# Grouping the score products of the maxima by type, and beginning two output tiles inside the attention

## What was changed

It alters the order of TensorE's instructions in the maxima and at the attention's end, and some instructions of ScalarE and VectorE around them. Per head, the fp32r products of all three key parts come first and the bf16 products behind them. The key sums come by a transpose in place of a product, one head earlier, so that none stands behind the halo; their copies on ScalarE take the sign and stand behind the four Silu pairs and a small Exp. The first head waits for one copy of keys fewer. The turning of the maxima stands ahead of the bias product of the first sample part. In the second pass, the first 4 products of output tile 0 stand ahead of the last batch's value products, those of tile 1 behind them and ahead of the last totals; the other 4 of both tiles follow the attention. VectorE's division of a pair of heads stands one step earlier, and ScalarE's exponential of the sample scores four steps later.

```diff
@@ -694,6 +694,17 @@
                     if k == GROUPS[g][1] - 1:
                         m.then_inc(acc_done, 1)
 
+            def out0_part(o, ks):
+
+                g = G_OUT0 + o
+                for k in ks:
+                    i = FIRST[g] + k
+                    if k == 0 or i % PT_ == 0:
+                        pe.wait_ge(w_in[slot(i // PT_)], 16 * loads(i // PT_))
+                    m = pe.matmul(PS[:, bank(g), 0:N0], weight(i), MIX0[:, k, :], start=k == 0, stop=k == KT - 1)
+                    if k == KT - 1:
+                        m.then_inc(acc_done, 1)
+
             def split_product(g, x, n, need=None, along=1):
 
 
@@ -796,19 +807,18 @@
                 base = (0, 3)[u % 2]
                 pe.wait_ge(kr_ready, u // 2 + 1)
                 for b, lo, hi in key_parts(NKEY):
-                    out = PS[:, base + b, 0:hi - lo]
-                    pe.matmul(out, QZR[:, u, :], KR[:, u // 2, lo:hi], start=True, stop=False)
-                    m = pe.matmul(out, NSELB[:, u, :], CB[:, lo:hi], start=False, stop=b > 0)
-                    if b == 0:
-                        m = pe.matmul(PS[:, base, 0:P], IDB[:], MQB[:], start=False, stop=True)
-                m.then_inc(mx_done, 1)
+                    pe.matmul(PS[:, base + b, 0:hi - lo], QZR[:, u, :], KR[:, u // 2, lo:hi], start=True, stop=False)
+                for b, lo, hi in key_parts(NKEY):
+                    pe.matmul(PS[:, base + b, 0:hi - lo], NSELB[:, u, :], CB[:, lo:hi], start=False, stop=b > 0)
+                pe.matmul(PS[:, base, 0:P], IDB[:], MQB[:], start=False, stop=True).then_inc(mx_done, 1)
 
             def halo_scores(u):
                 base, rows = (0, 3)[u % 2], NH * HP
                 for b, lo, hi in key_parts(NKEY):
+                    for c in range(HT):
+                        pe.matmul(PS[0:rows, base + b, 0:hi - lo], QBH[:, c, :], KR[:, c, lo:hi], start=c == 0, stop=False)
+                for b, lo, hi in key_parts(NKEY):
                     out = PS[0:rows, base + b, 0:hi - lo]
-                    for c in range(HT):
-                        pe.matmul(out, QBH[:, c, :], KR[:, c, lo:hi], start=c == 0, stop=False)
                     m = pe.matmul(out, NBDB[:], CB[:, lo:hi], start=False, stop=b == 1)
                     if b == 0:
                         m = pe.matmul(PS[0:rows, base, 0:2 * P], IDB[:, 0:rows], MHB[:, 0:2 * P], start=False, stop=True)
@@ -826,8 +836,8 @@
             def key_sums(u):
 
                 pe.wait_ge(c_ready, 1)
-                for s in (u - 1,) if u < NH else (u - 1, u):
-                    m = pe.matmul(PS[:, 6, s * NH:(s + 1) * NH], LFT[:, s * P:(s + 1) * P], const("nsel", NH), start=True, stop=True)
+                for s in (u,) if u < NH - 1 else (u, u + 1):
+                    m = pe.transpose(PS[:, 6, s * NH:(s + 1) * NH], LFT[:, s * P:(s + 1) * P], IDN[0:NH, 0:NH])
                 m.then_inc(ckt_done, 1)
 
             def sample_scores(u):
@@ -843,10 +853,10 @@
                     for c in range(HT):
                         k = KTP[:, :, c * PAGE:(c + 1) * PAGE] if b == 0 else KTR[:, c, MCOL:NKP]
                         pe.matmul(PS[32 * c:32 * (c + 1), base + b, 0:hi - lo], QBD[:, c, :], k, start=True, stop=False)
-                    m = pe.matmul(out, const("nbds"), CSP[:, lo:hi], start=False, stop=b == 0)
                     if b == 0:
                         maxima_turned()
-                    else:
+                    m = pe.matmul(out, const("nbds"), CSP[:, lo:hi], start=False, stop=b == 0)
+                    if b:
                         m = pe.matmul(out, IDN, const("ms"), start=False, stop=True)
                 m.then_inc(mx_done, 1)
 
@@ -854,15 +864,16 @@
             pe.wait_ge(qbd_ready, 2)
             pe.wait_ge(cst_bf, 7)
             pe.wait_ge(cb_ready, 2)
-            pe.wait_ge(k_taken, HT * NCK)
+            pe.wait_ge(k_taken, HT * NCK - 1)
             for u in range(NH + 1):
                 if u == 1:
+                    pe.wait_ge(k_taken, HT * NCK)
 
                     pe.wait_ge(lft_taken, 3)
                 if u >= 2:
                     pe.wait_ge(mx_ready, u - 1)
                 (own_scores if u < NH else halo_scores)(u)
-                if u:
+                if u < NH:
                     key_sums(u)
             sample_scores(NH + 1)
 
@@ -934,8 +945,9 @@
 
             per_pair = NSLOT // BATCH
             pe.wait_ge(rq_ready, 1)
-            for b in range(HT * per_pair + 1):
-                if b < HT * per_pair:
+            last = HT * per_pair
+            for b in range(last + 1):
+                if b < last:
                     biases(b)
                     scores(b)
                 if b == 2:
@@ -948,6 +960,13 @@
                     values(b - 1)
                 if b % per_pair == 1 and b > 1:
                     totals(b // per_pair - 1)
+                if b == last - 1:
+
+                    pe.wait_ge(conv_mixed, HT)
+                    pe.wait_ge(taken, G_Q + HT)
+                    pe.wait_ge(exp_done, BATCH * b)
+                    out0_part(0, range(HT))
+            out0_part(1, range(HT))
             totals(HT - 1)
 
             def first_stats(l):
@@ -967,7 +986,7 @@
 
             def summed(l, x, need=None):
                 g, n = NORMS[l]
-                for o in range(KT):
+                for o in range(0 if l else 2, KT):
                     (split_product if l % 2 and not NATIVE[l // 2] else product)(g + o, x, n, need if o == 0 else None)
                 first_stats(l)
                 if l == len(BEHIND):
@@ -994,14 +1013,14 @@
                     split_product(g + m, X2, n)
                 summed(2 * i + 1, H2, lambda k: pe.wait_ge(h_ready, NF * i + k + 1))
 
-            def out0_need(k):
-                if k == 0:
-                    pe.wait_ge(conv_mixed, HT)
-                if k >= HT:
-                    pe.wait_ge(att_ready, k - HT + 1)
-                    pe.wait_ge(satt_ready, 1)
-
-            summed(0, lambda k: MIX0[:, k, :], out0_need)
+            pe.wait_ge(att_ready, HT - 1)
+            pe.wait_ge(satt_ready, 1)
+            for o in range(2):
+                out0_part(o, range(HT, KT - 1))
+            pe.wait_ge(att_ready, HT)
+            for o in range(2):
+                out0_part(o, (KT - 1,))
+            summed(0, lambda k: MIX0[:, k, :])
             ffn(0, G_GU0, N0)
 
 
@@ -1119,15 +1138,15 @@
             act.activation(CSTAT[:, 1, :], CSTAT[:, 0, :], ACT.Sqrt, bias=EPS).then_inc(csd_ready, 1)
             keys(3, round_rest)
 
-            act.wait_ge(ckt_done, NH)
-            act.copy(CKT[:, 0:(NSLOT - 1) * NH], PS[:, 6, 0:(NSLOT - 1) * NH]).then_inc(ckt_ready, 1)
-            act.activation(CKT[:, (NSLOT - 1) * NH:], PS[:, 6, (NSLOT - 1) * NH:NSLOT * NH], ACT.Identity, bias=const("bigm")).then_inc(ckt_ready, 1)
-
             act.wait_ge(cnrm_ready, 1)
             for k in range(HT):
                 act.activation(MIX0[:, k, 0:PQ], CONV[:, k, 0:PQ], ACT.Silu, bias=prm(R_LAB + k), scale=prm(R_LAG + k))
                 act.activation(MIX0[:, k, PQ:], CONV[:, k, CO_S:], ACT.Silu, bias=prm(R_LAB + k), scale=prm(R_LAG + k)).then_inc(conv_mixed, 1)
 
+            act.activation(STAT[:, 2, 184:185], ONE[:, 0:1], ACT.Exp)
+            act.wait_ge(ckt_done, NH)
+            act.activation(CKT[:, 0:(NSLOT - 1) * NH], PS[:, 6, 0:(NSLOT - 1) * NH], ACT.Copy, scale=-1.0).then_inc(ckt_ready, 1)
+            act.activation(CKT[:, (NSLOT - 1) * NH:], PS[:, 6, (NSLOT - 1) * NH:NSLOT * NH], ACT.Identity, bias=const("bigm"), scale=-1.0).then_inc(ckt_ready, 1)
 
             for n in range(NSTEP):
                 act.wait_ge(st_done, n // BATCH + 1)
@@ -1140,7 +1159,7 @@
                     h = n % NSLOT * NH + n // NSLOT * 2 + e
                     m = act.activation(PT[:, n % (2 * BATCH), e, :], score(n, e, PQ), ACT.Exp, bias=CKT[:, h:h + 1])
                 m.then_inc(exp_done, 1)
-                if n == 1:
+                if n == 2 * BATCH - 1:
                     act.wait_ge(sneg_ready, 1)
                     act.activation(PSP[:], banks(6, P, (NPAGE + 1) * P), ACT.Exp, bias=MX[:, NMAX:NMAX + 1]).then_inc(sexp_done, 1)
 
@@ -1459,7 +1478,7 @@
                 if n == 2 * NSLOT + 1:
                     dve.wait_ge(sback_done, 1)
                     dve.tensor_copy(MIX0[:, HT:, PQ:], PS[:, 6, 0:HT * NQ].rearrange("p (c q) -> p c q", c=HT)).then_inc(satt_ready, 1)
-                if s == 2 * BATCH and p:
+                if s == 2 * BATCH - 1 and p:
                     attended(p - 1)
             attended(HT - 1)
 
```

## What the kernel has to compute

```python
def fox_attend(q, c_q, pos_q, k, v, c_k, pos_k):
    s = jnp.einsum('bqhd,bkhd->bhqk', q, k).astype(jnp.float32) * (HEAD_DIM_B ** -0.5)
    bias = jnp.transpose(c_q, (0, 2, 1))[:, :, :, None] - jnp.transpose(c_k, (0, 2, 1))[:, :, None, :]
    mask = pos_k[None, :] <= pos_q[:, None]
    s = jnp.where(mask[None, None], s + bias, -jnp.inf)
    p = jax.nn.softmax(s, axis=-1)
    return jnp.einsum('bhqk,bkhd->bqhd', p.astype(v.dtype), v)
...
mix_p = jnp.concatenate([conv_out, att.reshape(b, -1, ATT_B_CH)], axis=-1) @ w_out_even[i]
xp = layer_norm(DEEPNORM_ALPHA * xp + mix_p, ln_mix_g[layer], ln_mix_b[layer])
```

## Baseline

| | |
|---|---|
| time, three runs | 538.87, 559.38, 614.72 us (median 559.38) |
| the profiled execution | 539.15 us, its span 537.3 us (core 1, the slowest of 8; the others 532.0 to 536.3 us) |
| granted TensorE clock of the cores | 0.987 to 0.996 |
| TensorE products, weight loads | 513.9 us (96%), 495.7 us (92%) |
| VectorE, ScalarE, GpSimd | 270.5 us (50%), 198.5 us (37%), 105.4 us (20%) |
| mean busy share of the DMA engines, mean rate | 59.0% in the main queue, 201 GB/s |
| chain that ended last, by engine | PE 91%, DMA 4%, DVE 3%, ACT 1% |

### One profiled run, no edit

One profiled execution on the slowest core, in us unless ns is written; L12 is line 12 of the kernel. 1 busy time (PEld: TensorE's weight loads), 2 busy tenths in 40 slices (PEclk: granted clock), 3 DMA queues, 4 the chain that ended last, 5 costly groups with the idle time before them and its releaser, 6 DMA issues.

```text
span 537.3 us, 10590 instructions; the slowest of 8 cores (532.0 to 537.3 us)
## 1 busy us (share of the span) xinstructions
PE 513.9 (96%) x4349; PEld 495.7 (92%) x4349; DVE 270.5 (50%) x577; ACT 198.5 (37%) x457; POOL 105.4 (20%) x162
## 2 busy tenths in 40 slices
PE   3989999999998999999999999999999999999993
PEld 3979999999965769999999999999999999999993
DVE  0046889433864662699988856757616000000004
ACT  0035321214507672578888756520034000001002
POOL 4005888307350003600000002100030000000210
PEclk9999999999999998999999999999999999999997
DMA  8699020101281073677777766699896898885971
GB/s 245 229 302 324 8 83 15 69 0 32 74 272 71 1 237 109 228 258 270 246 274 264 247 226 243 226 307 305 274 298 230 292 304 276 297 273 206 155 245 43
DMA packets 17921, 108.23 MB, mean 201 GB/s; under 512 B 2700, under 2 KB 4092, under 8 KB 5712
## 3 DMA queue, kind: packets, MB, share of 16 engines
q1 hardware_dynamic: 16560, 104.45, 59.0%
q0 software_dynamic: 1312, 3.09, 2.0%
HBM read 106.04 MB, written 1.50 MB: 200 GB/s over the span
## 4 chain that ended last, share of the span: by engine, by line
PE 91%; DMA 4%; DVE 3%; ACT 1%; issue 1%; SPq 0%; ACTq 0%; DVEq 0%
PE PS L693 39%; PE PS L709 16%; PE PS L710 7%; PE PS L722 6%; PE PS L723 6%; PE PS L724 6%; DMA RINGW<-in_w_stream 2%; PE PS L890 2%; DMA XOWN<-in_x_own 2%; PE PS L902 2%; PE PS L800 1%; PE PS L875 1%; PE PS L801 1%; DVE Z L1554 1%; PE PS L830 1%
## 5 line engine op out<-in xcount | busy, mean ns | idle before, releaser
L1255 DVE TENSOR_TENSOR RINGL<-RINGW,WHI 128x1024 fp32r<-128x1024 f32 x61 | 73.7, 1222 | 16.2 <-ACT WHI L1152 16.2
L709 PE MATMUL PS<-X,WHI 128*128 128x302 f32 x320 | 80.8, 342 | 0.1
L710 PE MATMUL PS<-X,RINGL 128*128 128x152 f32 x320 | 75.0, 234 | 0.0
L693 PE MATMUL PS<-XA,RINGW 128*128 128x136 f32 x640 | 74.4, 278 | 0.0
L693 PEld LDWEIGHTS PS<-XA,RINGW 128*128 128x128 f32 x640 | 74.3, 189 | 0.0
L1152 ACT CAST WHI<-RINGW 128x1024 fp32r<-128x1024 f32 x62 | 63.8, 1045 | 0.0
L710 PEld LDWEIGHTS PS<-X,RINGL 128*128 128x128 f32 x320 | 61.3, 192 | 0.0
L709 PEld LDWEIGHTS PS<-X,WHI 128*128 128x128 f32 x320 | 60.3, 188 | 0.3 <-DVE X L1537 0.3
L709 PE MATMUL PS<-H,WHI 128*128 128x302 f32 x176 | 44.3, 342 | 0.0
L693 PE MATMUL PS<-XOWN,RINGW 128*128 128x181 f32 (+1 forms) x192 | 33.7, 343 | 10.6 <-DMA RINGW<-in_w_stream 10.1
L693 PEld LDWEIGHTS PS<-XOWN,RINGW 128*128 128x128 f32 x192 | 32.8, 216 | 11.3 <-DMA RINGW<-in_w_stream 7.6
(11 more groups left out here) (283 smaller groups left out, 1027.4 us busy)
## 6 DMA issues: line engine op xcount, KB each, us to landing
RINGW<-in_w_stream SPq DMA_DIRECT2D x88, 1024.0 KB, 5.8
XCARAW<-in_x_keys SPq DMA_DIRECT2D x2, 1064.0 KB, 9.0
XCBRAW<-in_x_keys SPq DMA_DIRECT2D x2, 1064.0 KB, 6.9
WKRAW<-in_w_k SPq DMA_DIRECT2D x2, 1024.0 KB, 16.7
WVRAW<-in_w_v SPq DMA_DIRECT2D x1, 1040.0 KB, 10.9
WVRAW<-in_w_v SPq DMA_DIRECT2D x2, 520.0 KB, 13.7
RINGW<-in_w_stream SPq DMA_DIRECT2D x2, 512.0 KB, 8.1
CST<-in_consts SPq DMA_DIRECT2D x1, 872.5 KB, 9.8
```

The lines of the kernel that those rows point to most:

```text
L693: m = pe.matmul(PS[:, bank(g), 0:n], weight(i), x(k), start=k == 0, stop=k == GROUPS[g][1] - 1)
L709: pe.matmul(PS[:, bank(g), 0:2 * n], WHI[:, no % HRING, i % HTL, :], x[:, k, 0:2 * n], start=k == 0, stop=False)
L710: m = pe.matmul(PS[:, bank(g), 0:n + n % 2], low_place(i // PT_)[:, i % PT_, :], x[:, k, 0:n + n % 2], start=False, stop=k == last)
L1255: return dve.tensor_tensor(out, raw, hi.bitcast(F32), ALU.subtract)
```

## Measured

New time over old: 0.9933, so faster.

The changed kernel takes 535.41 us in the median of 16 runs (533.13 at the least), the kernel before 538.81 us in the median of 16 runs beside them (536.26 at the least); the ratio is 0.9933 with a 95% interval of 0.9907 to 0.9959. By the ratio that is 3.6 us less (the medians differ by 3.4 us), where 7.9 us were forecast; the time lies above the forecast's 531.3 us and inside its range of 527.5 to 538.5 us.

What follows compares the result with a forecast made beforehand. TensorE was taken to set the end, waiting for short steps of other engines. Terms 2.4 + 0.7 + 1.5 + 0.4 + 3.4 = 8.4 us; 7.9 us off 539.15 us gave 531.3 us, range 527.5 to 538.5 us.

Steps and rivals of the forecast that it cites:

- TensorE falls to about 1.25 us a head: In the maxima, grouping types and the transpose make VectorE's reduction the limit: 0.3 us for each of 8 heads, 2.4 us.
- The first head's wait for the last key copy: At the start of the maxima, the first head's 0.73 us wait for the last key copy goes; 0.7 us in the sum.
- Behind the halo: After the halo's last product, moving key sums, ScalarE's copies and the sample's bias product turns the maxima sooner: 1.5 us gained.
- The second pass's beginning: At the start of the second pass, 0.4 us more gained.
- The attention's end: At last sums and first output tile, eight convolution products and earlier division fill waits for sums, division and exponentials: 3.4 us.
- What follows is a chain on TensorE that shifts as a whole: Behind the changed stretches, later work on TensorE shifts as a whole, so 7.9 us come off the profiled 539.15 us.
- The danger named: ScalarE's new order delays sample scores, some 2 us, hiding earlier gains, and the weight stream doesn't follow: time 541 us.

Runs made afterwards that it cites:

- the front of the change alone: Changes up to the second pass, with attention's end, output tiles and division as in the kernel before; no comparable time, halo to second pass 6.9 us.

## Review

### Why the gain was half of the forecast

The main cause: the slowest core sets the time, and on the slowest cores the maxima gave nothing, because VectorE begins its first reductions there up to 2.2 us late while GpSimd issues its requests beside them. The profiled execution's slowest core of before and that of after differ by 4.7 us: 3.2 us from the second pass's beginning through the attention's end, 1.1 us behind the halo, 0.9 us ahead of the first head, and minus 0.5 us in the heads (12.4 us before, 12.9 after); the stretches ahead and behind add up to 0.1 us. Against the 8.4 us of the forecast's terms, 2.9 us are missing in the heads, and 1.95 us of these are the late starts (12.89 us, where four cores took 10.94). In the 13 executions of the changed kernel with all cores at full clock the slowest core is always one of cores 0 to 3; their slowest has a median span of 533.5 us, that of cores 4 to 7 529.1 us. In 9 such executions of the kernel before, 8 of them taken beside later runs, the two medians are 537.7 and 536.6 us. For all of these but the two profiled executions only the spans are known, so that the late starts as the reason there are inferred.

- "TensorE falls to about 1.25 us a head, so that VectorE's reduction becomes the limit at about 1.3 us: 2.4 us" for 8 heads. This is the step that failed. On an undisturbed core heads come every 1.37 us and TensorE remains the limit; the stretch falls from 12.4 to 10.9 us, 1.4 us. On cores 0 to 3 VectorE begins its reductions late, which the forecast had nowhere, and the stretch takes 11.4 to 14.6 us; of the 14.6 us about 1.7 us are TensorE at half clock behind the longest of these waits. With all of GpSimd's requests but one gather moved away from the heads, all six cores at full clock took 10.9 us; with the weight stream moved away instead, cores 0 to 3 still took 12.8 to 14.6 us.
- Why the head was mis-sized: the forecast took 0.35 us off TensorE's 1.60 us a head for the grouping by type and the transpose together, without saying how much each brings; 0.23 us came. With the grouping alone a head's scores took 1.21 us in place of 1.28. Before, a bf16 product's start lies some 0.33 us behind that of a 512-column fp32r product, which looks like a price of the change of type; but an fp32r product's record started 0.04 us behind that of a 512-column bf16 product, before that one's 0.22 us were over, so that part of the distance is overlap. The larger part of a head's 0.23 us comes from the key sums: the transpose has one record and takes 0.15 us where the product had two, 0.32 us.
- The first head's wait for the last key copy, 0.7 us: about as forecast, 0.9 us on most cores (104.2 to 103.3 us for the stretch ahead of it).
- Behind the halo, 1.5 us forecast: 1.1 us came. The maxima are turned 1.6 us sooner, about as forecast (its 3.25 us counted from the key sums' start; from the start of the halo's last product it is 3.4 us, and now 1.8), but the sample's products, which the change puts behind the turning, keep TensorE busy for 1.9 us, until 0.5 us after VectorE has made the row. The forecast followed VectorE's chain alone.
- The second pass's beginning, 0.4 us forecast: 0.2 us with the front of the change alone. The wait for ScalarE mostly changes its place, from the first value products to the turning of the sample's weights (0.5 us before, 0.4 us after).
- The attention's end, 3.4 us forecast: the slowest core gained 3.2 us with the second pass's beginning in it, but not for the reason given, so that the match in size is luck. Of the 3.9 us that the first output tile took on the slowest core before (3.8 us counted from the totals' end), 1.7 us were read as waiting for the last division; they were TensorE at half clock, 0.50 granted from 202.9 to 206.3 us, behind the 1.2 us wait for the last sums. On the five cores whose clock held, the stretch from the second pass's first product to the sums fell from 50.2 to 48.6 us, 1.6 us; on the three whose clock fell, by 3.2 us. With the attention's end alone changed, all 8 cores took 48.8 us and no clock fell there, 1.4 us under the cores that had kept theirs. The early division alone gave 0.8 us of that, and the eight moved products are left with the rest. By the Trainium skill (TensorE: Matmul & The Clock Gate, "Part 1: The HAM clock gate") the throttled clock is the resting state and activity releases it; this case's rows are in keeping with it, the clock at 0.50 shortly behind the wait of 1.2 us on three cores and nowhere at that place in the changed kernel, though five cores with the same wait kept theirs.
- "What follows is a chain on TensorE that shifts as a whole": nearly. From the sums to the end it is 316.8 to 316.9 us on all cores before, 316.8 to 317.4 us after, and 317.4 us on the slowest core.
- The danger named, that ScalarE's new order of its work holds up the sample scores: it did not come. TensorE begins them 0.13 us behind the start of the halo's last product (162.57 and 162.70 us).

What the runs leave open: why the late starts fall on cores 0 to 3 in the traces of the changed kernel, of its front alone and of the late weight stream, and on cores 5, 6 and 7 in the trace of before. Whether GpSimd's requests or the transfers that they start make VectorE late was not separated either. And since no time of the kernel with GpSimd's requests moved away can be compared, what the late starts cost the 8-core time is read from the stretches. In the one trace of it that moved nearly all of them ahead, three of six cores waited 1.3 to 1.8 us for the weight stream further on, so that the 1.95 us would not all have come back there.

### What to carry to other kernels

Before a gain per core is put into the sum, look at the same stretch on all cores: the slowest core of the run after need not be that of before, and a stretch that falls into two groups of cores (50.2 and 51.9 us here) has a second cause in it. Where products seem to wait behind a stall, read the granted clock of that window first. And when a stage is made to start earlier, see what the other engines do beside its new place: here GpSimd's requests lie beside the first two reductions in both kernels, and the late starts made the heads longer by 0.7 to 1.0 us on three cores before, and after by 0.5 to 2.1 us on three cores and by 3.7 us, half clock included, on a fourth.

### What the runs showed of the hardware that was not expected

- VectorE's tensor_reduce of a PSUM tile (1.24 us) began 0.3 to 2.2 us late beside GpSimd's DMA requests on 19 of 40 full-clock cores, over the six kernels that have them there; with the requests elsewhere, no second reduction was late on 10 of 10 cores. Late or on time, the reduction itself took 1.24 us.
- Two VectorE tensor_scalars on 8 partitions took 3.94 us beside two GpSimd tensor_tensors, and 0.70 us without them. The Trainium skill (SBUF — State Buffer, "Who interferes with whom") has it that VectorE in a two-port mode and GpSimd block each other fully, tensor_scalar among the operations that can enter such a mode; the rows are in keeping with it, the second tensor_scalar ending 0.02 us behind the second tensor_tensor, but that they ran in that mode isn't shown. The same section says that a tensor_reduce never contends on this chip; here the reductions kept their length and only their starts were late, and whether those come through that port isn't shown.
- A gap in TensorE's work was followed by half clock on some cores and not on others with a like gap. At the attention's end, behind 1.2 us, it cost 1.7 us on three of eight cores before and on one of four with the front of the change alone. In the maxima the clock fell behind gaps of 0.9, 1.35, 1.5 and 2.0 us on four cores, three times for 3.4 us and once from 154.3 to 167.9 us, and held behind gaps of 0.8 to 1.9 us on eleven others.
- The start of an fp32r product's record says little of when its columns stream: 0.04 us behind the start of a 512-column bf16 product in the kernel before; and the next product's start lies 0.34 us behind a run's first fp32r product of 512 columns, 0.24 us behind its second, in the kernel after. Over a whole head, one run of fp32r products in place of three gave 0.07 us.
